# Moving the sums and the readout of the adaptive-norm vectors in a two-block transformer kernel

**Trace summary.** The page is one execution under the profiler, slowest core; times in us unless marked ns, Lnnn a source line. Parts: engine busy times, 40 slices in busy tenths (PEclk is TensorE's granted clock), DMA queues, the critical chain, the costliest instruction groups (busy, mean ns, idle before and its releaser), DMA issues. The chain is left out here.

```text
span 2480.7 us, 32206 instructions
## 1 busy us (share of the span) xinstructions
PE 2305.7 (93%) x11283; PEld 1901.0 (77%) x11283; DVE 1442.4 (58%) x2162; ACT 773.6 (31%) x1405; POOL 1393.0 (56%) x1372
## 2 busy tenths in 40 slices
PE   6898999999999999989978988899999999999995
PEld 2778889888887877867756767787788888888874
DVE  1753665678782899957778968858612222221236
ACT  3321112223221788833333248724210000000012
POOL 2537555755985788547679643376755633333360
PEclk9899999999999899989989989999999999999997
DMA  8436345414566655352233575552222211111121
GB/s 279 151 94 197 110 133 170 178 53 152 161 200 183 183 167 162 94 182 85 56 120 106 161 174 168 146 215 88 92 76 78 93 51 52 45 45 47 52 68 68
DMA packets 180446, 305.92 MB, mean 123 GB/s; under 512 B 34940, under 2 KB 73528, under 8 KB 179008
## 3 DMA queue, kind: packets, MB, share of 16 engines
q1 hardware_dynamic: 140512, 222.75, 30.6%
q10 hardware_dynamic: 39776, 81.12, 8.9%
HBM read 247.14 MB, written 56.66 MB: 122 GB/s over the span
## 5 line engine op out<-in xcount | busy, mean ns | idle before, releaser
L1162 PE MATMUL PS<-HXH,WH 128*128 128x512 f32 (+1 forms) x1904 | 758.2, 398 | 57.2 <-POOL WL L1046 10.2
L1043 POOL TENSOR_SCALAR WH<-RAW 128x512 fp32r<-128x512 f32 (+1 forms) x466 | 338.9, 727 | 773.5 <-PE PS L1164 637.7
L1164 PE MATMUL PS<-HXH,WL 128*128 128x512 f32 (+1 forms) x1904 | 750.0, 394 | 0.0
L1163 PE MATMUL PS<-HXL,WH 128*128 128x512 f32 (+1 forms) x1904 | 749.9, 394 | 0.0
L1046 POOL TENSOR_TENSOR WL<-RAW,WH 128x512 fp32r<-128x512 f32 (+1 forms) x466 | 633.5, 1359 | 39.0
L1162 PEld LDWEIGHTS PS<-HXH,WH 128*128 128x128 f32 (+1 forms) x1904 | 361.2, 190 | 144.4 <-issue 12.8
L1164 PEld LDWEIGHTS PS<-HXH,WL 128*128 128x128 f32 (+1 forms) x1904 | 360.4, 189 | 79.8 <-issue 2.1
L1163 PEld LDWEIGHTS PS<-HXL,WH 128*128 128x128 f32 (+1 forms) x1904 | 361.2, 190 | 78.8 <-issue 3.6
L2427 DVE TENSOR_TENSOR TM<-PS,TM 128x512 f32<-128x512 f32 x44 | 28.4, 686 | 365.8 <-ACT TM L1846 365.8
L1846 ACT ACTIVATE TM<-PS 128x512 f32<-128x512 f32 x44 | 23.9, 596 | 550.5 <-PE PS L1164 550.4
L2440 DVE TENSOR_TENSOR Y<-PS,Y 128x2048 f32<-128x2048 f32 x40 | 91.7, 2292 | 116.9 <-PE PS L1164 116.8
(11 more groups left out here) (313 smaller groups left out, 4100.8 us busy)
## 6 DMA issues: line engine op xcount, KB each, us to landing
RAW<-in_ada_w SPq DMA_DIRECT2D x160, 256.0 KB, 2.8
RAW<-in_w_ffn_in SPq DMA_DIRECT2D x224, 128.0 KB, 2.1
RAW<-in_w_in_ab SPq DMA_DIRECT2D x88, 256.0 KB, 2.7
RAW<-in_w_in SPq DMA_DIRECT2D x56, 256.0 KB, 2.6
RAW<-in_w_ffn_out SPq DMA_DIRECT2D x56, 256.0 KB, 2.6
XR<-XX ACTq DMA_DIRECT2D x3, 4096.0 KB, 12.1
XX<-XR ACTq DMA_DIRECT2D x3, 4096.0 KB, 14.9
RAW<-in_w_in_c SPq DMA_DIRECT2D x40, 256.0 KB, 2.6
```

The costliest lines, as they stand in the source:

```text
L1043: g.tensor_scalar(WH[:, sw, 0:m], RAW[:, r, 0:m], 1.0, 0.0, ALU.mult, ALU.add).then_inc(gpsimd_done, 1)
L1162: mm(out, wh, xh, start=first, stop=False, **kw)
L1163: mm(out, wh, xl, start=False, stop=False, **kw)
L1164: return mm(out, wl, xh, start=False, stop=last, **kw)
```

**Old kernel.**

- median of 3 runs (lowest to highest): 2482.6 us (2480.03 to 2485.95)
- profiled execution: its own time, its span: 2482.6 us, 2480.7 us
- PE (TensorE matmul) busy: 2305.7 us, 93%
- PEld (weight load): 1901.0 us, 77%
- DVE (VectorE): 1442.4 us, 58%
- POOL (GpSimd): 1393.0 us, 56%
- ACT (ScalarE): 773.6 us, 31%
- mean granted TensorE clock: 0.968

**Reference program.**

```python
def adaln(cond, w, b):
    m = jax.nn.silu(cond) @ w + b
    return jnp.split(m, 3, axis=-1)          # shift, scale, gate

# first block, layer 0 (mixer_ab, with a Fourier mix) and layer 1 (window attention)
shift, scale, gate = adaln(c[:, None, :], ada_w[layer], ada_b[layer])
h = rms_norm(x, norm_g[layer]) * (1.0 + scale) + shift
x = x + gate * y

# second block: hybrid mixer (attention and a convolution), then a gated FFN
mod = c_act @ ada_w[i] + ada_b[i]
sh1, sc1, g1, sh2, sc2, g2 = [m[:, None, :] for m in jnp.split(mod, N_MOD, axis=-1)]
...
x = x + g2 * rms_norm_2(y, ffn_post_g[i])
```

**Change tried.** The diff moves events in the list and alters no arithmetic. Vector 4 is worked out later: its first half behind the layer `gb` on `h0`, with its sums after product 5 instead of 3, and its second half between the two Fourier stages, with its sums in the first layer `abo` instead of in `gb` on the context; the order in which raw tiles are loaded moves with it. Vectors 6 and 7 (layers `g`), 8, 10 and 9 (layers `co`) and 11 (a layer `fi`) keep their sums, and their readout comes behind the layer's event instead of ahead of it.

```diff
     w = weights("ab", "gb")
-    adav(4, 0)
     lin(("gb", "h0"), "ab", "gb", "h0", w)
     ev("spat", ("spat", "c"), part="c")
+    adav(4, 0)
     ev("adapost", ("adapost", 4, 0), v=4, n=0)
-    adav(4, 1)
     ev("abfetch", "abfetch")
-    lin(("gb", "h1"), "ab", "gb", "h1", w, mid=("adac", 4, 0), midk=3)
+    lin(("gb", "h1"), "ab", "gb", "h1", w, mid=("adac", 4, 0))
     for a in range(10):
         if a == 4:
-            ev("adapost", ("adapost", 4, 1), v=4, n=1)
-            lin(("gb", "c"), "ab", "gb", "c", w, last=True, mid=("adac", 4, 1))
+            lin(("gb", "c"), "ab", "gb", "c", w, last=True)
         ev("abload", ("abload", a), a=a)
     for odd in (0, 1):
         w = [slot("split", ("dft", 2 * r + i, 0), None) for r in (odd, odd + 2) for i in range(2)]
+        if odd:
+            adav(4, 1)
         ev("dft", ("dft", odd), odd=odd, ws=w)
@@
+        if (g, p) == (0, "h0"):
+            ev("adapost", ("adapost", 4, 1), v=4, n=1)
         if (g, p) == (0, "h1"):
             ev("statpost", ("statpost", 1, "h0"), n=1, part="h0")
         lin(("abo", g, p), "abo", g, p, w[g], last=p != "h1", midk=7 if p == "c" else 5,
-            mid={(0, "h1"): ("stat", 1, "h0"), (1, "c"): ("stat", 1, "h1")}.get((g, p)))
+            mid={(0, "h0"): ("adac", 4, 1), (0, "h1"): ("stat", 1, "h0"), (1, "c"): ("stat", 1, "h1")}.get((g, p)))
@@
             if early:
                 mid = ("adac", early, None)
+            lin(("g", g, p), "c", ("g", g), p, w, last=p == "h1", mid=mid)
+            if early:
                 ev("adapost", ("adapost", early, None), v=early, n=None)
-            lin(("g", g, p), "c", ("g", g), p, w, last=p == "h1", mid=mid)
@@
             late = {(0, "h0"): 8, (1, "h0"): 10, (1, "h1"): 9}.get((g, p))
+            lin(("co", g, p), "co", g, p, w, last=True, midk=4,
+                mid=("adac", late, None) if late else ("stat", 2, "h0"))
             if late:
                 ev("adapost", ("adapost", late, None), v=late, n=None)
-            lin(("co", g, p), "co", g, p, w, last=True, midk=4,
-                mid=("adac", late, None) if late else ("stat", 2, "h0"))
@@
         for p in x2:
+            hidden(ch, p, w, last=p == "h1", mid=("adac", 11, None) if (ch, p) == (4, "h1") else None)
             if (ch, p) == (4, "h1"):
                 ev("adapost", ("adapost", 11, None), v=11, n=None)
-            hidden(ch, p, w, last=p == "h1", mid=("adac", 11, None) if (ch, p) == (4, "h1") else None)
```

**Predicted.** The prediction took TensorE, busy 93% of the span, to bound the kernel wherever the change touches it. Its terms, 5.5 + 2.9 + 3.6 + 4 = 16 us, gave 2498 us, 8 times in 10 between 2490 and 2505 us.

**Effect.** The kernel now needs 1.1% more time.

| | before | after |
|---|---|---|
| median (lowest to highest), four runs each | 2484.27 us (2480.03 to 2487.07) | 2512.49 us (2510.68 to 2514.68) |
| ratio, 95% interval | | 1.0114 (1.0098 to 1.0130) |
| span of the profiled execution | 2480.7 us | 2521.1 us |

The change makes the kernel some 28 us slower. The profiled execution of after is one of its longer ones: the two traces differ by 40 us, some 12 us more than the medians do. Source lines after the change stand three higher: 2367 has become 2370, 2203 (the readout) 2206.

A forecast was written before the change was run, and what follows sets the result against it.

The forecast's parts named there:

- The readouts: Behind the layers' own readings: co's two present waits grow 5.5 us together, one new wait 2.9; FFN chunk 4 about 3.6.
- The lower clock: Behind the two new waits, in co and FFN chunk 4, the granted clock falls: 2 us each, 4 us together.
- The layers g: VectorE reads nothing in these layers, so the order of its work stays the same; no term in the sum.
- Vector 4's move: Saves perhaps 0.5 us, puts some 10 us of VectorE work ahead of the second Fourier stage's readings; counted as zero.
- The strongest way: Waits in co absorbed where VectorE sets the pace, vector 4's move removes 2.3 us; 3.3 us stay, time 2486 us.

**Why the forecast had the direction right and the size wrong.**

The forecast was 2498 us, 16 us above the 2482.6 us it started from, all of it from readouts that move behind the reading of their layer's banks. The kernel took 2512.5 us against 2484.3, and the main cause is two causes of nearly equal size, measured apart: the readouts alone make it 13.6 us slower, the later work on vector 4 alone 15 us. The step that failed is the term for vector 4, which the forecast put at zero.

**The readouts: right.** The reasoning was that a readout behind the reading of the layer's own banks cannot come before the layer's last matmul, and that the next layer needs the bank set it frees. With the readouts alone moved, TensorE's waits for them in the layers co grew from 8.0 to 16.2 us; forecast were 2 x 2.73 + 2.9 = 8.4 us more. In chunk 4 of the FFN the new wait was 3.7 us, forecast 3.6. That the sizes in co agree so closely is in part luck: in five other traces with these readouts in their old places the waits there came to 4.3 to 7.8 us, and in one of them the first, which the forecast took to be there already, was missing.

**The lower clock: right at one of two waits.** The estimate was 2 us behind each of the two new waits, in chunk 4 of the FFN and behind the second of the layers co. With the readouts alone moved, TensorE falls back by 5.7 us around the wait in the FFN. The wait itself is 3.7 us of this; the other 2.0 us go to the matmuls behind it, which for a while start 0.43 us apart instead of 0.23:

```profile
2030.90 0.50 PE L1163 MATMUL PS<-AHH,WH 128*128 128x512 f32 x1 [3.73 <-DVE MOD L2204]
2031.24 0.39 PE L1164 MATMUL PS<-AHL,WH 128*128 128x512 f32 x1
2031.47 0.40 PE L1165 MATMUL PS<-AHH,WL 128*128 128x512 f32 x1
...
2032.55 0.63 PE L1163 MATMUL PS<-AHH,WH 128*128 128x512 f32 x1
2032.98 0.63 PE L1164 MATMUL PS<-AHL,WH 128*128 128x512 f32 x1
```

The granted clock is 0.83 from 2030 to 2040 us there. Around the new wait in co (3.2 us) TensorE falls back by only 3.5 us, and the granted clock from 1130 to 1140 us is 1.00. So 2.3 us show, where 4 us had been estimated. This is no large part of the miss: the 16 us forecast for the readouts lie within the interval of the measured 13.6 us (9 to 19 us).

**The layers g: right.** VectorE reads nothing there, so the readout's new place should do nothing. With the readouts alone TensorE's wait there was 1.7 us (1.5 before). The 4.0 us in the trace of the full change is not this: with vector 4's sums put behind the splitting and the readouts as before, one trace shows 3.9 us too, and the other runs about 1.6. What makes an execution take one or the other was not found.

**Vector 4's move: the step that failed.** The forecast saw some 10 us of VectorE work come ahead of the readings of the second Fourier stage, beside a wait of 2.3 us, and counted it as zero, against a saving of some 0.5 us. It costs 15 us. Moving the second half of this vector's work alone cost 13 us, so the first half has no measurable share. The 16 sums stood in a gap where VectorE had nothing else ready (387.8 to 397.9 us, next work at 401.66); now they run from 431.3 to 441.6 us, where the readings of the second stage are due and everything behind them in VectorE's list waits. Three waits of TensorE come of it.

- For weights, 7.4 us. The forecast had looked at VectorE's order and not at the queue of loads. The eight raw tiles share four buffers with all weights and hold them until VectorE gets to its sums; the last two tiles of the Fourier weights are behind them. With these two put ahead of the raw tiles the wait vanished, and the kernel lost 9 us on before instead of 15.
- For VectorE's splitting, hidden by the first. With the tiles ahead, this wait was 7.0 us against 2.3 in before. So it would have come even without the wait for weights: the sums had no room.
- For the readout, 5.0 us in the trace of the change, 3.4 to 3.7 us in others. It stands behind 24 splittings that end at 482.54 us, while TensorE is done with the first abo layer some 5 us earlier. Putting it ahead of eight of them removed this wait, but the kernel was no faster (2493.8 against 2493.5 us), as a wait of 2.5 us for an abo layer's reading took its place.

The waits are not the whole of it. With vector 4 alone moved, TensorE falls back by 14.2 us from the end of `gb` to the layers abo, while its waits for weights and for the readout come to 10.9 us. The granted clock from 440 to 450 us is 0.66 there (0.83 in before) and from 480 to 490 us 0.83 (1.00 in before), so the lower clock behind the new waits has a share; no run measures it by itself.

The splittings are longer as well. They are the same 24 instructions, 24.5 us in before and 29.3 us after. GpSimd was busy for 18.42 of 24.54 us beside them before and 28.36 of 29.36 us after, since its weight splitting came late too. First before, then after, busy time of PE, PEld, DVE, ACT and POOL, the granted clock and DMA over just these stretches:

```profile
442.68:467.22 24.54, 23.64 (x97) 19.41 (x98) 24.47 (x24) 6.49 (x16) 18.42 (x17) 0.93 0.27 89
```

```profile
453.18:482.54 29.36, 23.89 (x112) 19.73 (x112) 29.29 (x24) 3.92 (x11) 28.36 (x25) 1.00 0.31 101
```

By the Trainium skill (SBUF — State Buffer, section "SBUF: two separate sides") a VectorE instruction with two inputs in SBUF and a GpSimd instruction that reads SBUF block each other for a whole instruction, as they share a pair of ports. The trace agrees as far as it goes: the 16 longer splittings took 676 to 1773 ns each in before, 691 to 1785 ns after, and a mean of 1174 and 1360 ns, so it is the share of slow ones that rose. With the readouts alone moved, where VectorE's work up to here is ordered as in before, the 24 took 26.1 us beside a GpSimd busy for 23.13 of 26.11 us, so their length went with GpSimd's share there too. No run here took GpSimd's work away to show it by itself.

The strongest way that the forecast saw to come out not slower, that the waits in co would be absorbed behind them and that vector 4's move would remove TensorE's 2.3 us wait for the splitting, did not come about: with the readouts alone 13.6 us stayed to the end, and with vector 4 alone the wait for the splitting was still 2.4 us, with two new waits beside it.

What stays open: with the tiles ahead and the readout early, vector 4's move still costs 8 to 9 us (ratio 1.0032, interval 1.0018 to 1.0046). The traces show one chain that it meets. The kernel loads the residual again only when the last splitting is done, and VectorE's reading of the first abo layer needs the residual. In before the splittings end at 467.22 us, and this reading starts at 484.63:

```profile
484.63 2.73 DVE L2367 SCALAR_TENSOR_TENSOR XX<-PS,MOD,XX 128x512 f32<-128x512 f32 x4 [17.41 <-DMA XX<-XR]
```

With the tiles ahead and the readout early they end at 476.44 us and it starts at 493.66, 9 us later, again behind a wait of some 17 us for the load. So where this load comes last, whatever makes the splittings end later holds back this reading, and an earlier readout does not help with that. No run took the load away to show its share by itself. Putting the sums behind the splitting took the loss in the Fourier stages from 9.8 down to 0.5 us, but made a new wait of 12.1 us, so no run shows the whole of it gone.

**What to carry to other kernels.**

When work is moved in a list that several engines walk in order, check its new place in every queue it stands in: on the engine that does it, and in the ring of load buffers, where tiles for a late consumer hold up whatever is loaded behind them. A readout that frees a bank set belongs ahead of the reading of the running layer's own banks, if its sums are ready in the middle of that layer. Ten microseconds of work cost nothing that shows in a gap of their engine; here they cost 13 us where a busy engine waited for what stood behind them.

**What was not expected of the hardware.**

In the run that put the sums behind the splitting, the load of 4 MB for the residual was issued at 466.48 us. Of the eight tiles of 256 KB for vector 4, the first four were issued before it and landed some 2.7 us after their issue; the last four were issued behind it and took 13 to 16 us, and VectorE waited 11.74 us for the first of them. No run loads these tiles at this place without the residual beside them. The kernel's own spread was also larger than its first three runs showed (2480.03 to 2485.95 us): 19 runs of the kernel before on one chip went from 2475.4 to 2489.4 us.
